# Gate sums by four wide matmuls, and filler matmuls in the last delta-rule round

## What was changed

The 8, 8 and 36 small matmuls of the three gate sums become four: one over all eight tiles for each of the two sums of `gt`, and two that accumulate into one region for `lf`. The last of them multiplies ones by `lf_before`, in which column block `t` holds the sum of `lf` over the tiles before `t`; VectorE makes it with one memset and seven linked additions. In the last round's levels 3 to 6, where `spread` has nothing to do, TensorE runs one `keep_busy` matmul of 320 columns whose result nobody reads.

```diff
+        lf_before = part(wk, 4200 + 144 * 7, QT, 8)
...
-            for t in range(QT):
-                nc.tensor.matmul(ps[:, 7, 256 + 4 * t:260 + 4 * t], upper[:], gt[:, t, G_G, :], start=True, stop=True)
-            for t in range(QT):
-                nc.tensor.matmul(ps[:, 7, 288 + 4 * t:292 + 4 * t], ones[:], gt[:, t, G_G, :], start=True, stop=True)
-            for t in range(QT):
-                for u in range(t + 1):
-                    ins = nc.tensor.matmul(ps[:, 7, 320 + 8 * t:328 + 8 * t], upper[:] if u == t else ones[:],
-                                           lf[:, u, :], start=(u == 0), stop=(u == t))
-            ins.then_inc(gates_ready, 1)
+            nc.tensor.matmul(ps[:, 7, 256:288], upper[:], gt[:, 0:QT, G_G, :], start=True, stop=True)
+            nc.tensor.matmul(ps[:, 7, 288:320], ones[:], gt[:, 0:QT, G_G, :], start=True, stop=True)
+            nc.tensor.matmul(ps[:, 7, 320:384], upper[:], lf[:, 0:QT, :], start=True, stop=False)
+            nc.tensor.matmul(ps[:, 7, 320:384], ones[:], lf_before, start=False, stop=True).then_inc(gates_ready, 1)
...
             link(vv.tensor_scalar(lf[:], h[:, :, 8:16], -1.0, None, ALU.mult))
+            link(vv.memset(lf_before[:, 0, :], 0.0))
+            for t in range(1, QT):
+                link(vv.tensor_tensor(lf_before[:, t, :], lf_before[:, t - 1, :], lf[:, t - 1, :], ALU.add))
...
                     spread(behind_x(r)[s - 1])
+                    if r == ROUNDS - 1 and s >= 3:
+                        keep_busy(pe, 1)
                     pe.wait_ge(gd["xc"], 6 * r + s)
```

## The program it belongs to

```python
def gated_delta_rule(q, k, v, g, beta, s0):
    ...
    gc = jnp.cumsum(prep(g), axis=-1)
    ...
    decay = jnp.exp(jnp.where(causal, gc[..., :, None] - gc[..., None, :], -jnp.inf))
    ...
    lmat = jnp.where(strict, jnp.einsum('nbhid,nbhjd->nbhij', kb, kc) * decay, 0.0)
    t_inv = lax.linalg.triangular_solve(eye + lmat, ...)
    ...

def fox_prompt(q, k, v, logf):
    c = jnp.cumsum(logf, axis=1)
    ...
        s = s + c_blk[..., :, None] - c_t[:, :, None, :]
    ...

def even_mixer(h, e, s0, buf0, fox_past, P):
    proj = h @ P['w_in_e'][e]
    ...
    g = -jnp.exp(P['a_log'][e].astype(F32)) * jax.nn.softplus(a_in + P['dt_bias'][e].astype(F32))
    ...
    logf = jax.nn.log_sigmoid(proj[..., OFF_FB:].astype(F32) + P['b_f'][e].astype(F32))
```

## The kernel as it stood

| | |
|---|---|
| median of 3 runs | 3876.82 us (3875.17 to 3878.09) |
| span of the profiled execution | 3879.2 us |
| TensorE matmul busy | 3683.0 us, 95% of the span |
| TensorE weight load busy | 3360.1 us, 87% |
| VectorE busy | 1566.1 us, 40% |
| ScalarE busy | 704.6 us, 18% |
| GpSimd busy | 1254.7 us, 32% |
| share of the chain that ended last | TensorE 78%, VectorE 9%, issue 8%, ScalarE 3% |
| TensorE clock in 40 slices, tenths | 9 in nearly all, 6 in the eleventh (970 to 1067 us), 8 in the last |

### One profiled run, no edit

The page is one execution under the profiler, slowest core; times in us unless marked ns, Lnnn a source line. Parts: engine busy times, 40 slices in busy tenths (PEclk is TensorE's granted clock), DMA queues, the critical chain, the costliest instruction groups (busy, mean ns, idle before and its releaser), DMA issues.

```text
span 3879.2 us, 55488 instructions
## 1 busy us (share of the span) xinstructions
PE 3683.0 (95%) x22709; PEld 3360.1 (87%) x22709; DVE 1566.1 (40%) x1563; ACT 704.6 (18%) x1030; POOL 1254.7 (32%) x654
## 2 busy tenths in 40 slices
PE   9988899899999989999999999989998999999997
PEld 7766667688898969899999989848997999999997
DVE  3046498634162062413131336995206241313132
ACT  3034322122111130201010111113113120101010
POOL 2011011323131304344444436603130434444442
PEclk9999999999699999999999999999999999999998
DMA  2000255644324241111111111321424111111111
GB/s 91 33 11 0 73 184 167 126 121 120 123 66 173 88 158 66 38 44 49 44 49 44 49 38 56 96 63 44 146 93 163 61 38 46 47 49 44 48 45 60
DMA packets 87239, 296.21 MB, mean 76 GB/s; under 512 B 10937, under 2 KB 12106, under 8 KB 80434
## 3 DMA queue, kind: packets, MB, share of 16 engines
q1 hardware_dynamic: 69906, 198.02, 16.8%
q0 software_dynamic: 17184, 95.99, 7.0%
HBM read 268.08 MB, written 26.94 MB: 76 GB/s over the span
## 4 chain that ended last, share of the span: by engine, by line
PE 78%; DVE 9%; issue 8%; ACT 3%; DMA 1%; POOL 1%; DVEq 0%; POOLq 0%; SPq 0%; ACTq 0%
PE ps L570 51%; PE ps L540 6%; PE ps L555 2%; PE ps L641 2%; PE ps L1442 1%; PE ps L801 1%; PE ps L1817 1%; PE ps L1435 1%; PE ps L1444 1%; DMA w_raw<-wallb 1%; PE ps L820 1%; PE ps L1822 1%; PE ps L1400 1%; DVE la L2291 1%; DVE la L519 1%
## 5 line engine op out<-in xcount | busy, mean ns | idle before, releaser
L304 POOL TENSOR_TENSOR w_hi<-w_raw,ones 128x1024 fp32r<-128x1024 f32 x192 | 465.9, 2427 | 1248.4 <-PE ps L570 1136.7
L570 PE MATMUL ps<-h_hi,w_hi 128*128 128x344 f32 x3072 | 657.2, 322 | 28.1 <-DVE h_lo L513 23.0
L570 PE MATMUL ps<-h_lo,w_hi 128*128 128x344 f32 x3072 | 653.5, 321 | 0.0
L570 PE MATMUL ps<-h_hi,w_lo 128*128 128x344 f32 x3072 | 650.7, 320 | 0.0
L305 POOL TENSOR_TENSOR w_lo<-w_raw,w_hi 128x1024 fp32r<-128x1024 f32 x192 | 556.1, 2896 | 15.1
L570 PEld LDWEIGHTS ps<-h_hi,w_hi 128*128 128x128 f32 x3072 | 516.8, 188 | 38.2 <-DVE h_lo L513 25.3
L570 PEld LDWEIGHTS ps<-h_lo,w_hi 128*128 128x128 f32 x3072 | 521.3, 189 | 0.0
L570 PEld LDWEIGHTS ps<-h_hi,w_lo 128*128 128x128 f32 x3072 | 513.8, 188 | 0.0
L570 PE MATMUL ps<-a_lo,w_hi 128*128 128x344 f32 x1536 | 325.9, 320 | 0.0
L570 PE MATMUL ps<-a_hi,w_hi 128*128 128x344 f32 x1536 | 325.8, 320 | 0.0
L570 PE MATMUL ps<-a_hi,w_lo 128*128 128x344 f32 x1536 | 324.3, 319 | 0.0
(11 more groups left out here) (441 smaller groups left out, 4284.3 us busy)
## 6 DMA issues: line engine op xcount, KB each, us to landing
w_raw<-wallb SPq DMA_DIRECT2D x224, 512.0 KB, 3.5
xT<-vpool SPq DMA_DIRECT2D x128, 256.0 KB, 2.9
xT<-kpool SPq DMA_DIRECT2D x64, 256.0 KB, 3.2
xT<-kpool POOLq DMA_DIRECT2D x64, 256.0 KB, 3.8
xT<-cmk POOLq DMA_DIRECT2D x16, 1024.0 KB, 5.1
la<-cmv POOLq DMA_DIRECT2D x14, 1024.0 KB, 7.3
w<-wall SPq DMA_DIRECT2D x13, 1024.0 KB, 5.3
x<-x_spill SPq DMA_DIRECT2D x32, 270.0 KB, 10.9
```

The lines of the kernel that those rows point to most:

```text
L304: S["pool"].link(nc.gpsimd.tensor_tensor(w_hi[:, s], w_raw[:, s], one, ALU.mult))
L570: ins = nc.tensor.matmul(ps[:, 3 * (j % 2) + n, 0:N3], wt[:, j % 2, k, :], src[:, k, n * N3:(n + 1) * N3], start=(k == chunks[0] and n_pas ...
```

## Measured

Change in run time: -0.78%.

The changed kernel took 3848.3 us (median of 4 runs, 3844.51 to 3849.56) against 3877.45 us before: ratio 0.9922, 95% interval 0.991 to 0.9934, so some 30 us less, by the interval 26 to 35 us. The profiled execution has a span of 3846.4 us against 3879.2 us.

What follows compares the result with a forecast made beforehand. The prediction took TensorE to bound both places, the gate sums and the last round's levels: 3876.8 - 17 - 18 = 3842 us, or about 3860 us if the clock falls all the same. It predicted 3843 us, range 3836 to 3862.

Steps and rivals of the forecast that it cites:

- Gate sums, forecast 17 us: At the gate sums, eight instructions replace 104 on TensorE, taking 1.0 us plus about 0.4; saves some 17 us, carried to the end.
- 104 instructions become eight, and what follows starts earlier: At the gate sums, four two-pass matmuls remain; the query projection behind starts earlier, and the 17 us carry to the end.
- VectorE's eight new operations: Ahead of the gate sums, eight linked operations of about 0.22 us, 1.8 us in all, where VectorE stood idle for 59.88 us.
- Fillers, forecast 19 us less 1: Last round's four last levels: 46.62 us become about 27.6 at the upper clock, saving 19 us; four fillers cost at most 1.
- the doubtful step: Last four levels of the last round: the clock stays up with fillers holding less work than a spread, given 0.65.
- an estimate of 27.6: Last round's four last levels at the upper clock: four times 7.39 us less the 2 us group the last one lacks.
- The allowance of 1 us for the fillers: In the last four levels, a filler takes 0.7 us, hardly more than the gap, so four cost at most 1 us.
- The rival of the forecast: Fillers fail and the shifted schedule loses the clock elsewhere for as long: 3879 us; chances 0.05 within 0.2%, 0.02 slower.

## Review

### Why the prediction was right, and which sizes were off

The forecast was faster, 3843 us with a range of 3836 to 3862; it measured 3848.3 us, ratio 0.9922 (0.991 to 0.9934), and in a second measurement 3841.26 us, ratio 0.9908 (0.9884 to 0.9933). The main cause of the gain is that two stretches on TensorE's own path became shorter: the gate sums from 18.39 to 1.32 us, and the last four levels of the last delta-rule round from 46.62 to 27.80 us. With the sums alone changed the kernel took 0.995 of the time before (0.9934 to 0.9966), with the fillers alone 0.9956 (0.9939 to 0.9972); each part is a gain by itself, and together they are about the whole. The range was wide: with its upper end at 3862 us it would have held without any gain from the fillers too (some 3860 us), so it is the forecast of 3843 us, and not the range, that the fillers bear out.

**Gate sums, forecast 17 us.** The step "104 instructions become eight, and what follows starts earlier" was right: eight took 1.1 us, and the stretch up to VectorE's copy became 17.07 us shorter. VectorE's eight new operations cost nothing, because it still waited 41.28 us for the sums. The forecast took the 17 us from the measured length of the stretch, so they came out although it did not say why the old sums took so long. The clock had fallen to its lower level during them (granted 0.50 from 139.4 to 152.8 us, and 0.63 over 134 to 157 us, where it is 1.00 after the change). It stayed low in the first part of the query projection too (0.56 from 152.8 to 157 us): the sums were over 16.6 us sooner, and the projection 15 us later stood 18.5 us ahead. With 48 unused matmuls of 64 columns added, so that there were again 104 instructions, the stretch took 11.56 us at full clock. The old ones had taken 18.1 us, the eight take 1.1: so of the 17 us, by estimate, some 10.5 (11.56 less 1.1) were the number of instructions and some 6.6 (18.1 less 11.56) the lower clock, which is about half of the 13.4 us at 0.50.

**Fillers, forecast 19 us less 1.** That one unused 320-column matmul in each of the levels 3 to 6 keeps the clock up was the doubtful step, given 0.65, and it held. The clock stayed at 1.00 through levels 3 to 6, which took 27.80 us against an estimate of 27.6. The allowance of 1 us for the fillers was too large: a filler ended before ScalarE's copy was ready, and a level with one took 7.40 us, against 7.39 us for a level whose wait useful work (`spread`) fills. That a filler holds the clock was then shown from both sides. With the fillers alone the clock was up in the round near its old time, so it was not the earlier start of the round that did it. With a filler in level 3 only, the clock fell in level 4 and the kernel took 0.994 (0.992 to 0.9961), about what the sums alone gave.

**Busy is not enough.** With fillers of the same length made of 8-column matmuls, TensorE was busy for 19.81 of 20 us and the clock still fell, to 0.53 in the next 18 us; the kernel took 0.9947 (0.9922 to 0.9971), where the whole change took 0.9908 (0.9884 to 0.9933) on the same chip. The clock's fall is shown; the two intervals touch, so the size of the loss is not exact. The Trainium skill, page "TensorE: Matmul & The Clock Gate", section "What's actually happening", says that the clock is set by how busy the engine has recently been. The Trainium skill, same page, section "HAM oscillation — how this bites in real kernels", tells of falls in waits for data. The falls in levels without a filler, each with a wait of 0.69 us, would agree with that. The one at the gate sums does not: there TensorE was busy for all of the 23 us at a mean clock of 0.63.

**The distance to the forecast.** The sum was 34 to 35 us; the profiled execution had gained 35.16 us just behind the last round's levels, and its span ends 32.8 us ahead. Both terms had their size where they arose (17.07 and 18.82 us), but not all of the first arrived: level 3 of the last round began 15.46 us sooner, and what took the rest on the way is open. The measured gain of 30 us is smaller than the sum, but 34 us lies within its interval of 26 to 35 us. The times follow the mean granted clock, which differs between executions of the same kernel: in the second measurement 3839.57 us at 0.982 and 3851.77 us at 0.978. As a whole it gives 35.7 us by its ratio, with an interval of 26 to 45 us, so a small loss where the two parts meet is neither shown nor excluded. The rival of the forecast, that the moved schedule loses the clock elsewhere for as long, did not happen: the mean granted clock of the profiled execution rose from 0.972 to 0.979.

### What to carry to other kernels

Read the granted clock of a stretch before pricing it: a stretch at half clock can be worth more as a clock problem than as an instruction count, and the fall can begin while the busy share is 100%. A filler of useless work is free when it ends before the operand that TensorE waits for, but it has to be tested in the form that will run: here one 320-column matmul per wait held the clock in both profiles of the changed kernel, and three 8-column ones in the same time did not in theirs. Where many small products share a stationary matrix, let another idle engine prepare the moving side so that a few wide matmuls do.

### What the runs showed of the hardware that was not expected

The granted clock fell to its lower level while TensorE ran 8-column matmuls behind 4-column ones without a gap (13.40 of 13.4 us busy at 0.50), and did not during 96 instructions of 64 columns with the same kind of weight load (12.00 of 12 us busy at 1.00). At full clock such an instruction took 0.113 us with 64 columns (10.83 us for 96), and the first 16 of before took 0.115 us with 4 columns (1.84 us), so 64 columns cost no more than 4 there. In the last round without fillers the place of the fall was not fixed: level 3 in the kernel before, levels 1 and 5 with the wide sums alone, though the code of the round was the same.

A stretch like the gate sums is left in the changed kernel. Behind the last round TensorE runs 64 instructions of 2 columns without a gap, and the clock falls among them:

```profile
993.98 10.57 PE L1630 MATMUL ps<-wk,xT 128*128 128x2 f32 x64
...
994.00:997.00 3.00, 3.00 (x30) 3.00 (x29) 1.77 (x7) 2.30 (x3) 0.56 (x1) 1.00 0.22 90
997.00:1004.00 7.00, 7.00 (x37) 7.00 (x36) 4.05 (x4) 2.22 (x3) 0.00 (x0) 0.53 0.00 0
1004.00:1028.00 24.00, 21.29 (x99) 21.10 (x100) 1.21 (x7) 5.72 (x6) 9.91 (x5) 0.50 0.55 221
```

(The first line is from the timeline, the others are windows.) TensorE was busy for 7.00 of 7 us at 0.53, and the clock then stayed at 0.50 up to 1028 us. The kernel before has the same fall there (1.00 from 1029 to 1033 us, 0.50 from 1034 to 1040 us). No run changed these instructions, so what wider ones would gain is open.
